# Order of the first block's projections, of one residual load and of one value product, in a hybrid decoder layer on 8 cores

## What was changed

Three orders change; the amount of computation does not.

1. In the first block the queries (column groups 0 and 1) are projected first and the keys/values (group 2) after them. The four tiles' keys/values come before the halo tile's, and the loads are asked for in that order: x tiles 1 to 4 between the quarters of group 0, then group 1, group 2 and the halo's x. The transposes, the halo's sixteen matmuls and the first scores follow at the end.
2. In the conv group u = 0 of each block, the value product of attention step 1 moves from ahead of the third set of sixteen conv matmuls (g = 1) to the middle of it. On VectorE its evacuation now stands behind the conv arithmetic of that group, since the program text is what sets its order.
3. In the last block the fourth part of the residual rows, `xpl(3)`, is asked for ahead of `h1T_load(0)`.

```diff
-    ab_seq = [... for i in ((2, 0, 1) if w_ == "qkv" else range(n))]
+    ab_seq = [... for i in ((2, 0, 1) if w_ == "qkv" and p > 0 else range(n))]
...
-            if i == 0 and h < 3:
-                xload(h)
+            if i == 0:
+                xload(h + 1)
             load("pool", V(wsl[s], h * m, [[1, m]]), src[:, h * m:(h + 1) * m], ("w", s, h))
-            if i == 0 and h == 2:
-                xload(3)
-        if i == 0:
-            xload(4)
+        if i == 2:
+            xload(0)
...
+        own = tiles[-4:]
         if p == 0:
+            for cg in range(3):
+                wq[cg] = ab_take()
+                bk = [4 * (cg % 2) + i for i in range(4)]
+                for n_ in range(4):
+                    for i, tile in enumerate(own):
+                        if cg > 0:
+                            qkv_mm(cg, tile, bk[i], [n_])
+                        elif i <= n_:
+                            qkv_mm(cg, tile, bk[i], range(n_ + 1) if i == n_ else [n_])
+                        if n_ == 3:
+                            qkv_group(cg, tile, bk[i])
+                if cg < 2:
+                    ab_load()
+            q_tr(own[0], 4)
             dcopy(V(xhz, 0, [[2, 16], [1, 2]]), V(xTh, 126, [[128, 16], [1, 2]]))
-        own = tiles[-4:]
-        wq[2] = ab_take()
-        if p == 0:
-            (group 2 on five tiles by quarters, group 0 on four tiles with the k_tr between)
+            for i in range(4):
+                k_tr(own[i], (5, 6, 7, 5)[i])
+            qkv_mm(2, 0, 4, range(4))
+            qkv_group(2, 0, 4)
+            q_tr(own[1], 6)
+            k_tr(0, 7)
+            att_scores(0)
         else:
+            wq[2] = ab_take()
...
-        ab_load()
-        wq[1] = ab_take()
-        if p == 0:
-            (group 1 on four tiles by quarters, with q_tr(own[0], 3))
-            att_scores(0)
-            q_tr(own[1], 4)
-        else:
+            ab_load()
+            wq[1] = ab_take()
             q_step(1, own[0])
             q_step(1, own[1])
             q_tr(own[0])
             q_step(1, own[2])
+            q_tr(own[1])
             att_scores(0)
-            q_tr(own[1])
             q_step(1, own[3])
         ab_load()
         att_pv(0)
...
-            if a < 8:
+            if 0 < u < 7:
                 att_pv(a)
...
-            if a < 8 and a % 2 == 1:
+            if 1 < a < 8 and a % 2 == 1:
                 att_norm(a // 2)
-            conv_mm(s, 1, 6)
+            if u == 0:
+                conv_mm(s, 1, 6, range(8))
+                att_pv(a)
+                conv_mm(s, 1, 6, range(8, 16))
+                att_norm(0)
+            else:
+                conv_mm(s, 1, 6)
...
-        else:
+        xpl(3)
+        if p == 3:
             h1T_load(0)
-        xpl(3)
```

More of the change, by code:

```diff
@@ L377, in smalloc @@
         return o
-    ab_seq = [(w_, i) for p in range(4) for w_, n in (("qkv", 3), ("cbu", 8), ("out", 4)) for i in ((2, 0, 1) if w_ == "qkv" else range(n))]
+    ab_seq = [(w_, i) for p in range(4) for w_, n in (("qkv", 3), ("cbu", 8), ("out", 4)) for i in ((2, 0, 1) if w_ == "qkv" and p > 0 else range(n))]
     ab_n = [0, 0]
@@ L579, in qkv_group, with k_tr @@
                 rope(b, tile, 4, (kt, 0), [[64, 2], [128, 2], [1, 16]], i)
-        def k_tr(tile):
+        def k_tr(tile, b=None):
             tl = (tile - 1) % 4
-            b = nb()
+            b = nb() if b is None else b
             for c in range(2):
@@ L656, in q_step @@
             qn[0] += 1
+        own = tiles[-4:]
         if p == 0:
-            dcopy(V(xhz, 0, [[2, 16], [1, 2]]), V(xTh, 126, [[128, 16], [1, 2]]))
-        own = tiles[-4:]
-        wq[2] = ab_take()
-        if p == 0:
[L663 to L675, removed]
-            ab_load()
[L677 to L684, removed]
+            for cg in range(3):
[12 more added lines that the diff above has]
+            q_tr(own[0], 4)
+            dcopy(V(xhz, 0, [[2, 16], [1, 2]]), V(xTh, 126, [[128, 16], [1, 2]]))
+            for i in range(4):
[5 more added lines that the diff above has]
+            att_scores(0)
         else:
+            wq[2] = ab_take()
             for i, tile in enumerate(tiles):
```

## The computation

```python
proj = h @ w_in[l]                       # (B, S, 4608), D_MODEL = 2048
q, k, v, c_gate, b_gate, u = jnp.split(proj, SPLITS, axis=-1)
q = _partial_rope(q.reshape(b, s, 16, 64), positions)
k = _partial_rope(k.reshape(b, s, 4, 64), positions)
v = v.reshape(b, s, 4, 64)
attn = _sliding_window_attention(q, k, v, sinks[l])    # window 128
conv = _short_gated_conv(c_gate, b_gate, u, conv_w[l]) # depthwise, width 3
mixed = jnp.concatenate([_rms_norm(attn, g_attn[l]), _rms_norm(conv, g_conv[l])], axis=-1)
h = _layer_norm(ALPHA * h + mixed @ w_out[l], ln1_g[l], ln1_b[l])
ffn = (jax.nn.silu(h @ w_gate[l]) * (h @ w_up[l])) @ w_down[l]   # D_FF = 5632
h = _layer_norm(ALPHA * h + ffn, ln2_g[l], ln2_b[l])
```

## Where the time went without the edit

| | |
|---|---|
| time, three runs | 2717.85 us median (2709.48 to 3230.77) |
| profiled execution, own time | 2715.36 us |
| its span on the slowest core | 2714.3 us (other cores from 2704.1 us) |
| granted TensorE clock, mean of a core | 0.992 to 0.994 |
| TensorE busy | 2645.1 us (97%) |
| VectorE, ScalarE busy | 715.3 us (26%), 497.1 us (18%) |
| DMA engines busy, 0 to 860 us / 860 to 2600 us | 1.01 / 0.50 of 16 engines |
| chain that ended last | TensorE 91%, DMA 5% |

### One profiled run, no edit

How to read it: one execution, slowest core, us unless ns; L and a number is a source line. 1 busy time by engine, 2 the same in 40 slices (tenths; PEclk the granted TensorE clock), 3 DMA queues, 4 the chain that set the end, 5 groups by cost and what they waited for, 6 DMA issues and landing times.

```text
span 2714.3 us, 33704 instructions; the slowest of 8 cores (2704.1 to 2714.3 us)
## 1 busy us (share of the span) xinstructions
PE 2645.1 (97%) x13266; PEld 1213.5 (45%) x13266; DVE 715.3 (26%) x1454; ACT 497.1 (18%) x922; POOL 99.1 (4%) x191
## 2 busy tenths in 40 slices
PE   7999999999998999999999999999999999999998
PEld 3444444444443444444444444444444444444443
DVE  2445445444550410111100111124210111111026
ACT  1433433432431310000000001113100000000011
POOL 1010010010000000000000000000000000000000
PEclk9999999999999999999999999999999999999999
DMA  9999999999999585334544435457833354434352
GB/s 164 186 194 187 194 189 194 194 188 187 200 183 212 122 230 111 57 65 85 93 74 82 70 67 126 87 101 209 186 73 62 66 97 79 86 63 84 59 106 110
DMA packets 46619, 347.36 MB, mean 128 GB/s; under 512 B 4864, under 2 KB 4992, under 8 KB 19072
## 3 DMA queue, kind: packets, MB, share of 16 engines
q0 software_dynamic: 26928, 256.39, 56.0%
q1 hardware_dynamic: 19536, 88.82, 9.3%
HBM read 559.62 MB, written 41.94 MB: 222 GB/s over the span
## 4 chain that ended last, share of the span: by engine, by line
PE 91%; DMA 5%; another core or an unknown queue 2%; DVE 1%; ACT 1%; issue 0%; POOL 0%; DVEq 0%; ACTq 0%; POOLq 0%
PE ps L316 90%; DMA w<-w_qkv 5%; PE ps L320 1%; ACT pT L336 0%; DVE rowsf L357 0%; ACT qtok L339 0%; DVE ropeB L342 0%; DVE ropeA L342 0%; DVE pT L342 0%; DVE h1Ts L360 0%; POOL w L366 0%; DVE y L357 0%; POOL xT L366 0%; DVE atok L342 0%
## 5 line engine op out<-in xcount | busy, mean ns | idle before, releaser
L316 PE MATMUL ps<-h1T,w 128*128 128x512 bf16 x5632 | 1220.7, 380 | 17.0 <-DVE rows L357 12.4
L316 PEld LDWEIGHTS ps<-h1T,w 128*128 128x128 bf16 x5632 | 551.5, 98 | 683.9 <-issue 23.1
L316 PE MATMUL ps<-w,actT 128*128 128x512 bf16 x2640 | 571.6, 379 | 0.0
L316 PEld LDWEIGHTS ps<-w,actT 128*128 128x128 bf16 x2640 | 258.3, 98 | 311.5
L342 DVE TENSOR_TENSOR actT<-ps,sg 128x512 bf16<-128x512 f32 x176 | 121.7, 692 | 1012.2 <-PE ps L316 994.2
L316 PE MATMUL ps<-xT,w 128*128 128x512 bf16 x1536 | 344.6, 380 | 0.0
L336 ACT ACTIVATE sg<-ps 128x512 f32<-128x512 f32 x176 | 105.1, 597 | 1304.1 <-PE ps L316 1300.5
L316 PEld LDWEIGHTS ps<-xT,w 128*128 128x128 bf16 x1536 | 147.8, 98 | 181.3 <-issue 13.5
L316 PE MATMUL ps<-w,mT 128*128 128x512 bf16 x1024 | 222.3, 379 | 0.0
L357 DVE SCALAR_TENSOR_TENSOR rowsf<-rowsf,ps 128x512 f32<-128x512 f32 x128 | 88.0, 688 | 468.3 <-PE ps L316 468.3
L316 PE MATMUL ps<-w,xT 128*128 128x512 bf16 x768 | 176.9, 387 | 12.9 <-DMA w<-w_qkv 9.9
(11 more groups left out here) (102 smaller groups left out, 858.2 us busy)
## 6 DMA issues: line engine op xcount, KB each, us to landing
w<-w_gu POOLq DMA_DIRECT2D x44, 2048.0 KB, 15.9
w<-w_cbu POOLq DMA_DIRECT2D x32, 1536.0 KB, 32.5
w<-w_down POOLq DMA_DIRECT2D x30, 1408.0 KB, 11.4
w<-w_out POOLq DMA_DIRECT2D x32, 1024.0 KB, 26.7
w<-w_qkv POOLq DMA_DIRECT2D x18, 1024.0 KB, 44.1
h_scr<-rows SPq DMA_DIRECT2D x16, 1024.0 KB, 21.0
rowsf<-h_scr SPq DMA_DIRECT2D x16, 1024.0 KB, 24.4
xT<-xT_c POOLq DMA_DIRECT2D x16, 512.0 KB, 37.5
```

Of the source, the lines that this page charges most:

```text
L316: pr.add("pe", lambda e: e.matmul(out.ap, lhsT=lhsT.ap, rhs=rhs.ap, start=start, stop=stop), r=[lhsT, rhs], w=[out])
```

## On the chip

The edit saved 0.62% of the run time.

The change makes the kernel slightly faster: 0.9938 of before, 95% interval 0.9918 to 0.9959, that is about 17 us (11 to 22 us) from 2711 us. The lowest times are 2695.24 us after and 2709.48 us before.

What follows compares the result with a forecast made beforehand. TensorE, busy 97% of the span, was taken as the bound, with DMA engines also full in the mixer; 2715.4 + 4.5 + 6.5 - 5 - 6 = 2715.4, rounded to 2716 us, range 2706 to 2726 us (0.98 within 2%).

Steps and rivals of the forecast that it cites:

- net -6 us: Last block: the 12.4 us TensorE wait for the residual goes, but h1T and weight loads slip; net -6 us.
- The low end of the range, 2706 us: Whole kernel: h1T hardly later and the losses absorbed, giving 2706 us; faster by over 2% had chance 0.01.
- The new first block: First block: 2.6 us more matmuls left, about 3.5 us for late keys and halo, old 1.5 us wait gone; +4.5 us.
- The moved value product: Value product's evacuation on VectorE follows the y operations; scores wait about 1.6 us in each of four blocks, +6.5 us.
- the amount, 5 us: Between blocks: w_qkv loads, with 9.9 us of TensorE waits, absorb an estimated 5 us of first-block and value-product losses.
- The sum of these terms: Mixer: first block +4.5 us, value product +6.5 us, absorption by w_qkv waits -5 us.

## Afterwards

### Why the prediction was wrong

**The main cause.** The kernel is about 17 us faster because the fourth part of the residual is asked for ahead of h1T. With this one swap and nothing else the kernel took 0.9937 of before, the same as with the whole change (0.9938); with everything but this swap it took 1.0008. Before, this transfer of 1 MB stood behind 4 MB of h1T in the SyncE queue and landed 85.9 us after its request; with the change it took 48.5 us and landed 40 us sooner (845.6 instead of 886.0 us). The output projection's last PSUM banks could not be evacuated without it, and the FFN uses all eight banks in turn, so after 64 FFN matmuls TensorE stood still for 12.4 us (11.5 to 16.5 us, by core). From the first FFN matmul to the end the cores took 1857.2 us before and 1839.2 us after.

**The step that failed** is the term "net -6 us" for this swap. The prediction saw the wait and how it comes about, and that it would go. It then took half of it back, without a working for the amount: h1T and the weight loads behind it would slip, and 64 FFN matmuls would be over near 881 us. They were over at 867.5 us (860.41 us plus the 7.07 us that 32 matmuls take), and the term was -18 us. The low end of the range, 2706 us, did name the case of an h1T hardly later and of absorbed losses, but priced it at 9.4 us below before. (The sum of the terms is 2715.4 us; its rounding to 2716 us is a slip of no weight.) Three things were mis-sized in the term.

- *h1T as a whole did not slip.* On core 7 its second half landed at 860.2 us after and 867.2 us before, its first half at 851.6 and 851.2 us; the FFN began at 852.5 us. From 800 to 815 us before, the two queues took turns packet by packet: they moved 310 and 312 packets, the residual's of about 2 KB (0.61 MB / 312) and the weights' of about 7 KB (2.26 MB / 310). So a residual part is slow beside a converting weight, but it takes little from it: 13.9% of the engines' time. In front of h1T it ran while the first FFN weight had to be loaded anyway, and that weight landed at 844.1 us instead of 857.0 us, when h1T ran beside it. Then h1T had the engines to itself: from 846 to 852 us, 2.00 MB at 101.3% of the engines. The next weight is queued behind h1T's first half and was asked for at 852.3 us, and of h1T's 4.2 MB only 0.80 MB went after 852 us. The Trainium skill, "DMA: Bandwidth & Descriptors", section "Queues, rings and completion order", says that a DMA engine goes round its queues at packet granularity; the equal counts of 310 and 312 agree.
- *The last place was the worst.* Before, the residual's fourth part met the second and third FFN weights, of which neither was needed before it, and landed 18.7 us after h1T. Its last 27 packets made it so late: 5 of them went from 874 to 882 us, against 81 of the weights, and 22 after that, with the engines all but idle. On all eight cores it landed 1.2 to 1.5 us after the third weight. Five is also what one of the 16 engines moved of the weights (81 / 16), so these may be turns on a single late engine; the trace does not tell the engines apart, and this is not shown.
- *The clock.* A stall costs more than its length. After the 12.45 us wait the first 96 matmuls took 22.91 us; at full clock, 0.217 us each, they take 20.8 us. Together with the slow start after the 3.05 us wait for the first weight (8.52 us for 32 matmuls, 7.07 us later on; granted clock 0.70 from 858 to 862 us) that is 3.5 us which the prediction left out.

**What was right.** The new first block was to cost 4.5 us: the first conv group began at 80.49 us instead of 75.31 us, 5.2 us later, with the expected waits for the late keys (1.99 us) and for the exponential (2.21 us). The moved value product was to cost the next scores 1.6 us in each block: they waited 1.77 us (1.26 + 0.51) in the last one and 1.89 us in the first. The prediction also let the waits for w_qkv absorb part of such losses, and the runs speak for it: putting the value product back took away 6.4 us of waits and brought 3.9 us of waits for w_qkv, and the time stayed the same, 0.9935 against 0.9938. A plain delay of 10.4 us in the first block cost 5.7 us. But the amount, 5 us, was too small. The sum of these terms was +6 us; with all but the residual's swap the runs give 0.0008 of 2714 us, +2 us (-1.4 to +5.4 us). Losses of 5.2 and 6.4 us thus left 2 us: about 9 us were absorbed (6 to 13 us).

**What stays open.** It was not settled whether the new order of loads in the first block absorbs more than a delay does, nor was that order ever run alone. With the whole change all waits for w_qkv after the first block but 0.9 us on one core were gone; with the same mixer and h1T first again a median of 2.45 us was left. The executions differ too much for that.

### What to carry to other kernels

Within one DMA queue, put what frees a buffer or a PSUM bank ahead of the large load that feeds the next stage, and look for its landing time in the stage where the wait shows, not where the load is asked for. A transfer in small packets that goes beside a queue of large ones was slow itself here and cost them little, so moving it forward was nearly free; in the last place it stood behind loads that nobody waited for yet. In a stretch where the DMA engines are full and each block ends in a wait for its weights, a few us lost or saved on TensorE come back in part in that wait (4.7 us of a 10.4 us delay did here), so read that wait before pricing them.

### What the runs showed of the hardware that was not expected

The clock fell within the 12.45 us stall and came back a little after it: the stretches of core 7 before show a granted clock of 0.87 from 870 to 880 us, 0.50 from 880 to 890 us, which is the lower of the two levels (1.2 of 2.4 GHz), and 0.95 from 890 to 900 us. The columns are length, busy time and number of instructions of each engine, clock, DMA share and GB/s.

```profile
880.00:890.00 10.00, 3.07 (x8) 1.15 (x9) 2.97 (x13) 2.50 (x8) 0.00 (x0) 0.50 0.23 51
890.00:900.00 10.00, 10.00 (x46) 4.33 (x45) 6.38 (x16) 5.39 (x14) 0.00 (x0) 0.95 0.00 0
```

Short waits can be followed by a slow stretch too. In the first block after, several of them follow one another from 74 to 98 us (1.99, 0.54, 2.21, then 1.23 and 0.66 us); the granted clock is 0.57 from 98 to 102 us, and the 32 matmuls behind the last wait took 8.75 us, where they took 7.08 us before. It does not come each time. In the last block, with 1.26 and 0.51 us at that place, these matmuls took 7.08 us on core 7 and 8.77 us on core 4. On the four cores read, 7 of the 16 such places (four blocks each) were slow, 8.27 to 8.77 us. What decides it is not shown. These 1.7 us each were priced nowhere either.
